# A two-layer diffusion backbone: the second layer's image tiles ahead of its context tiles, sums one tile later, and a reordered beginning

### What is the reference?

```python
hx = modulate(rms_norm(x, g_pre_mix), sh1x, sc1x)        # shift and scale from silu(c) @ w_ada + b_ada
hc = modulate(rms_norm(ctx, g_pre_mix), sh1c, sc1c)
px = hx @ w_in                                           # [kv 288 | q 384 | b | c | u | fourier 512 each | gates 3072]
pc = hc @ w_in            # layer 0;  layer 1: only hc @ w_in[:, :288], keys and values
# attention, short convolution, Fourier mixing; gated sum @ w_out; residual
x = x + g1x * rms_norm(yx, g_post_mix)
x = x + g2x * rms_norm(moe(modulate(rms_norm(x, g_pre_ffn), sh2x, sc2x)), g_post_ffn)   # 32 experts, top 4
# ctx in the same way, in layer 0
```

### What was edited?

Three things. In layer 1 the image tiles are transposed, modulated and projected (kv, q) by themselves (`hx`), the context tiles (`hc`) are transposed after q, and their kv follows the tiles of b; the updates of tiles 2 and 3 from layer 0 stand inside layer 1's program, and PSUM banks are shifted so that the early tiles use those that the experts' sums leave first. In layer 0's branch stage each conditioning sum comes one y tile later. At the beginning of layer 0, the products `ada` and `pick` and the transposes have another order, two picks share one bank and one finish, and the kv chains take the chunks in the order 0, 4, 1, 5, ..., waiting for each by itself.

```diff
+BY_TURNS = [0, 4, 1, 5, 2, 6, 3, 7]
...
-        if 2 <= n <= 16 and n % 2 == 0:
-            return [(1, ORDER[n // 2 - 1])]
-        if 17 <= n <= 20:
-            return [(1, ORDER[n - 9])]
+        if 3 <= n <= 17 and n % 2:
+            return [(1, ORDER[(n - 3) // 2])]
+        if 18 <= n <= 21:
+            return [(1, ORDER[n - 10])]
...
+            g.shift = -len(g.emptied_at) % BANKS
+            by_half = [("act", "act", "dve", "dve")[j] for j in range(4)]
+            first = [(by_half[j], "hx", j) for j in range(4)] + [("act", "kv", n) for n in range(2)] + [("act", "q", n) for n in range(act)]
+            first += [(by_half[j], "hc", j) for j in range(4)] + [("act", "b", n) for n in range(4)] + [("act", "kv", n) for n in (2, 3)]
...
-                in_item("2", "c", ("psum", (l, "h", 1, KC - 1)))
+                in_item("2", "c", ("psum", (l, "hc", 3)))
...
# ScalarE
-                modulate(1)
-                wait_emptied(act_e, l, "h", 1, 3)
-                wait_emptied(act_e, l, "h", 1, KC - 1)
+                else:
+                    modulate_half("hx", 0)
+                    add_square(2)
+                    add_square(3)
+                    next_square(2)
+                    next_square(3)
+                    wait_emptied(act_e, l, "hx", 1)
+                    wait_emptied(act_e, l, "hx", 3)
...
                 split_in(1)
-                root(4, 8 + act)
+                if l == 0:
+                    root(4, 8 + act)
+                else:
+                    modulate_half("hc", 1)
                 for i, (name, f) in enumerate(IN_TILES):
+                    if l and i == 4:
+                        take_kv(2)
+                        take_kv(3)
+                        root(4, 8 + act)
...
# TensorE
-                    for a in range(4):
-                        ada(a)
-                        if a:
-                            pick(a - 1)
+                    ada(0)
+                    ada(1)
+                    pick(0)
+                    pick(1)
+                    ada(2)
...
-                        if l == 0 and n == 1 and k == 4:
+                        if l == 0 and k == 4:
+                            ada(3)
+                            pick(2)
                             pick(3)
...
+                def transpose_half(name, t0):
+
+                    pe.wait_ge(xn_ready[l], t0 + 2)
+                    for j in range(4):
+                        dst = group(l, name, j)
+                        for i in range(2):
+                            for t in range(2):
+                                cols = xn[:, t0 + t, :].rearrange("p (q k) -> p k q", k=KC)[:, 2 * j + i, :]
+                                ins = nc.tensor.transpose(dst[:, SEQ * i + P * t:SEQ * i + P * t + P], cols, ident[:, :])
+                        ins.then_inc(psum_full, 1)
+
+                def kv(t):
+
                     dst = group(l, "kv", t)
                     w = arrived(l, "kv")
-                    if t == 0:
-                        wait_emptied(pe, l, "h", 1, 3)
-                        wait_emptied(pe, l, "h", 1, KC - 1)
-                    chain(dst[:, 0:KV_END], [(hT[:, k, tile(t)], w[:, k, :]) for k in range(KC)]).then_inc(psum_full, 1)
+                    for i, k in enumerate(BY_TURNS):
+                        if l and t % 2 == 0:
+                            wait_emptied(pe, l, "hc" if t else "hx", k // 2)
+                        elif t == 0:
+                            wait_emptied(pe, l, "h", 1, k)
+                        ins = nc.tensor.matmul(dst[:, 0:KV_END], hT[:, k, tile(t)], w[:, k, :], start=i == 0, stop=i == KC - 1)
+                    ins.then_inc(psum_full, 1)
+
+                if l == 0:
+                    transpose_h(1, NTILE)
+                else:
+                    transpose_half("hx", 0)
+                    pe.wait_ge(combined, 2)
+                for t in range(act):
+                    kv(t)
+                if l:
+                    pe.wait_ge(x_updated[0], 2 * NTILE)
                 for t in range(act):
                     dst = group(l, "q", t)
...
+                if l:
+                    transpose_half("hc", 2)
 
                 for i, (name, f) in enumerate(IN_TILES):
+                    if l and i == 4:
+                        kv(2)
+                        kv(3)
...
# VectorE
                     finish_pick(0)
                     first_norm(2)
+                    first_norm(3)
                     stage_chunk(2)
+                    stage_chunk(3)
                     finish_pick(1)
-                    first_norm(3)
-                    stage_chunk(3)
-                    finish_pick(2)
-                    finish_pick(3)
...
-                modulate(1)
-                if l == 0:
+                if l:
+                    modulate_half("hx", 0)
+                    add_experts(2)
+                    add_experts(3)
+                    next_norm(2)
+                    next_norm(3)
+                else:
+                    modulate(1)
...
+                if l:
+                    modulate_half("hc", 1)
+                    for f in range(4):
+                        wait_full(dve, l, "b", f)
+                        split_in(f + 2)
                 mean_square(NTILE + act, [(4, 8, KVR), (8, 8 + act, QR)])
...
                     next_norm(0)
                     add_experts(1)
-                    add_experts(2)
                     next_norm(1)
-                    add_experts(3)
-                    next_norm(2)
-                    next_norm(3)
```

More of the change, by code:

```diff
@@ L53, in __init__ @@
         self.at, self.count, self.emptied_at = {}, {"act": 0, "dve": 0}, []
+        self.shift, self.bank_at = 0, {}
     def add(self, owner, *key):
         self.at[key] = len(self.emptied_at)
+        self.bank_at[key] = (len(self.emptied_at) + self.shift) % BANKS
         self.count[owner] += 1
@@ L119, in plan @@
         if l == 0:
-            for a in range(4):
+            for a in range(3):
                 g.add("dve", "ada", a)
-                if a:
[L123 to L130, removed]
+                if a == 1:
+                    g.add("dve", "pick", 0)
+        if l == 0:
+            for k in range(KC):
+                if k == 4:
+                    g.add("dve", "ada", 3)
+                    g.add("dve", "pick", 1)
+                g.add("act" if k < 4 else "dve", l, "h", 1, k)
+            first = [("act", "kv", n) for n in range(NTILE)] + [("act", "q", n) for n in range(act)] + [("act", "b", n) for n in range(4)]
+        else:
[3 more added lines that the diff above has]
+            first += [(by_half[j], "hc", j) for j in range(4)] + [("act", "b", n) for n in range(4)] + [("act", "kv", n) for n in (2, 3)]
+        for owner, name, n in first:
+            add(owner, name, n)
+        for name, owner in (("c", "act"), ("u", "dve"), ("f", "act")):
+            for n in range(4):
                 add(owner, name, n)
@@ L445, in bank @@
         def bank(*key):
-            b = G.at[key] % BANKS
+            b = G.bank_at[key]
             return ps[:, 512 * b:512 * b + 512]
@@ L608, in wait_modulation @@
             if l == 0 and n == 1:
-                wait_emptied(eng, "pick", 3)
+                wait_emptied(eng, "pick", 1)
             else:
@@ L924, in modulate, with modulate_half @@
                         ins.then_inc(emptied["act"], 1)
-                modulate(1)
-                wait_emptied(act_e, l, "h", 1, 3)
-                wait_emptied(act_e, l, "h", 1, KC - 1)
+                def modulate_half(name, s):
+                    wait_modulation(act_e, l, 1)
+                    for j in range(2):
+                        wait_full(act_e, l, name, j)
+                        for i in range(2):
+                            k = 2 * j + i
+                            ins = nc.scalar.activation(hT[:, k, SEQ * s:SEQ * s + SEQ], bank(l, name, j)[:, SEQ * i:SEQ * i + SEQ],
+                                                       ACT.Identity, scale=scaleT[l][0][:, s, k:k + 1], bias=shiftT[l][0][:, s, k:k + 1])
+                        ins.then_inc(emptied["act"], 1)
+                if l == 0:
+                    modulate(1)
+                    wait_emptied(act_e, l, "h", 1, 3)
+                    wait_emptied(act_e, l, "h", 1, KC - 1)
+                else:
[6 more added lines that the diff above has]
+                    wait_emptied(act_e, l, "hx", 3)
                 for k in range(KC):
@@ L936, in split_in, with take_kv @@
                         nc.scalar.activation(in_hi(i), in_columns(act_e, l, i), ACT.Copy).then_inc(w_hi_ready[l], 1)
-                for t in range(NTILE):
+                def take_kv(t):
                     wait_full(act_e, l, "kv", t)
@@ L941, in _ @@
                     nc.scalar.activation(kvlat[:, t, :], bank(l, "kv", t)[:, 0:KV_END], ACT.Copy).then_inc(emptied["act"], 1)
+                for t in range(act):
+                    take_kv(t)
                 for t in range(act):
```

(66 more changed lines are left out.)

### What does the profiler show before the change?

The page is one execution under the profiler, slowest core; times in us unless marked ns, Lnnn a source line. Parts: engine busy times, 40 slices in busy tenths (PEclk is TensorE's granted clock), DMA queues, the critical chain, the costliest instruction groups (busy, mean ns, idle before and its releaser), DMA issues.

```text
span 1670.7 us, 22672 instructions
## 1 busy us (share of the span) xinstructions
PE 1509.5 (90%) x7546; PEld 1057.6 (63%) x7546; DVE 918.2 (55%) x1579; ACT 600.2 (36%) x1034; POOL 352.3 (21%) x495
## 2 busy tenths in 40 slices
PE   5999999899988988999999987999899898888786
PEld 2677575677756755677776645776898664444442
DVE  1676779868885364777777734447566521101113
ACT  1322225423323433556665614334545411111111
POOL 3000000001112002555565520000011034333321
PEclk8999999999999989999999999999999899989898
DMA  9743330355576063899999973302345669999993
GB/s 330 265 151 130 126 141 11 101 202 177 176 276 229 1 254 129 315 363 361 364 370 369 357 245 129 126 29 101 121 158 221 248 254 413 416 414 415 416 382 145
DMA packets 122998, 393.88 MB, mean 236 GB/s; under 512 B 15556, under 2 KB 20116, under 8 KB 103472
## 3 DMA queue, kind: packets, MB, share of 16 engines
q1 hardware_dynamic: 104128, 359.42, 57.0%
q0 software_dynamic: 17440, 30.31, 5.2%
q10 hardware_dynamic: 1360, 3.23, 0.5%
HBM read 389.65 MB, written 30.50 MB: 251 GB/s over the span
## 4 chain that ended last, share of the span: by engine, by line
PE 66%; DMA 15%; DVE 13%; issue 3%; ACT 2%; SPq 1%; POOL 0%; POOLq 0%; DVEq 0%; ACTq 0%
PE ps L1217 12%; DMA ring<-in_w_up_e 10%; PE ps L1577 6%; PE ps L1555 4%; PE ps L1417 3%; PE ps L1540 3%; PE ps L1542 3%; PE ps L1541 3%; PE ps L1419 3%; PE ps L1418 3%; DVE Grow L1720 2%; PE ps L1313 2%; PE ps L1315 2%; PE ps L1314 2%; PE ps L1529 2%
## 5 line engine op out<-in xcount | busy, mean ns | idle before, releaser
L1555 PE MATMUL ps<-ring,oT_b 128*64 128x256 f32 x1152 | 155.1, 430 | 43.6 <-DMA ring<-in_w_up_e 43.6
L2082 DVE TENSOR_TENSOR ring_lo<-ring,m_lo 128x1024 fp32r<-128x1024 f32 x128 | 156.2, 1223 | 13.1 <-ACT m_lo L1099 3.7
L1555 PEld LDWEIGHTS ps<-ring,oT_b 128*64 128x64 f32 x1152 | 94.3, 154 | 96.0 <-DMA ring<-in_w_up_e 33.3
L1099 ACT ACTIVATE m_lo<-ring 128x1024 fp32r<-128x1024 f32 x128 | 135.7, 1062 | 41.8 <-PE ps L1542 31.5
L1417 PE MATMUL ps<-ring_lo,w_hi 128*128 128x512 f32 (+1 forms) x384 | 131.8, 343 | 4.7 <-DVE ring_lo L1908 4.6
L1720 DVE SCALAR_TENSOR_TENSOR Grow<-ring,small,Grow 128x512 f32<-128x512 f32 x182 | 131.1, 749 | 3.8
L2114 DVE TENSOR_TENSOR head<-ps,head 128x128 f32<-128x128 f32 (+1 forms) x68 | 23.9, 351 | 197.1 <-ACT head L1126 197.1
L1418 PE MATMUL ps<-h_lo,w_hi 128*128 128x512 f32 (+1 forms) x384 | 130.0, 339 | 0.0
L798 POOL TENSOR_TENSOR qkv<-qkv,head 128x512 f32<-128x512 f32 (+1 forms) x32 | 36.0, 1125 | 426.2 <-DVE head L1940 426.2
L843 POOL DMA_INDIRECT y_rows<-bT,small x68 | 99.2, 1459 | 27.3 <-issue 27.3
L1540 PE MATMUL ps<-m_lo,oT_lo 128*128 128x512 f32 x256 | 103.2, 403 | 0.0
(11 more groups left out here) (324 smaller groups left out, 3323.3 us busy)
## 6 DMA issues: line engine op xcount, KB each, us to landing
ring<-in_w_gate_e SPq DMA_DIRECT2D x68, 1024.0 KB, 9.8
ring<-in_w_up_e SPq DMA_DIRECT2D x68, 1024.0 KB, 13.6
ring<-in_w_ada SPq DMA_DIRECT2D x34, 1024.0 KB, 5.3
qkv<-in_w_down_e SPq DMA_DIRECT2D x34, 1024.0 KB, 9.3
ring<-in_w_in SPq DMA_DIRECT2D x13, 2048.0 KB, 10.2
cT<-in_w_down_e SPq DMA_DIRECT2D x17, 1024.0 KB, 9.4
fT<-in_w_down_e SPq DMA_DIRECT2D x17, 1024.0 KB, 10.9
qkv<-in_w_in SPq DMA_DIRECT2D x7, 2048.0 KB, 10.6
```

Source lines behind the costliest of these rows:

```text
L1099: nc.scalar.activation(pair(e_hi, j), pair(gu[u], j), ACT.Copy).then_inc(e_hi_ready, 1)
L1555: ins = nc.tensor.matmul(ps[64 * f:64 * f + 64, o:o + 256], xk, w, start=k == 0, stop=k == KC - 1, skip_group_check=True)
L2082: V.tensor_tensor(pair(gu_lo[u], j), pair(gu[u], j), pair(e_hi, j).bitcast(f32), ALU.subtract).then_inc(e_lo_ready, 1)
```

### How fast was the old version?

| | before |
|---|---|
| time, median of 3 | 1675.83 us (1674.41 to 1680.99) |
| profiled execution: time, span | 1672.44 us, 1670.7 us |
| PE busy (TensorE matmuls) | 1509.5 us, 90% |
| DVE busy (VectorE) | 918.2 us, 55% |
| ACT busy (ScalarE) | 600.2 us, 36% |
| chain that ended last | PE 66%, DMA 15%, DVE 13%, issue 3%, ACT 2% |

### What did the forecast say?

The kernel was taken as mostly bound by TensorE, which waits in the three places changed. Beginning 5 us, boundary 11.5 and sums 3.5 made 20 us off 1675.83: 1656 us, range 1649 to 1665.

### What happened to the run time?

Faster: a run takes 1.6% less time than it did.

The changed kernel takes 1649.83 us (median of 4 runs, 1648.69 to 1651.32) against 1676.47 us for the kernel before (4 runs, 1674.41 to 1680.99). The ratio is 0.9838, 95% interval 0.9816 to 0.9860: 1.6% faster, 26.6 us between the medians. Of the two profiled executions, before was at the low end of its runs (1672.44 us) and after took 1648.69 us, so the two traces explain 23.9 us of span (1670.7 to 1646.8), not all of the 26.6.

The account below looks back on a forecast made before the run.

Parts of the forecast that it names:

- The boundary: Between layers 0 and 1: image transposes start near 1012 us and the projection near 1015 instead of 1027.83; 11.5 us gained.
- Its doubts: Layer boundary: q's wait, context transposes costing half of 5.38 us again within h_lo's gap, later-freed weights; 11.5 kept from 13 us.
- q waiting on the context tiles' updates: Layer boundary: the query part waits for the context updates running on VectorE, costing perhaps 1 us.
- the input weights whose buffers are freed later: Layer boundary: the third input weight slot is freed later, costing perhaps 1 us of wait.
- The sums: Branch stage: TensorE waits 4.7 us for VectorE's pieces; one tile later most of it vanishes, 3.5 us gained.
- The beginning: Start of layer 0: the first projection starts at about 43.5 us instead of 48.62; 5 us gained.
- The end moves along: End of layer 1, DMA-bound: later weights load as buffers come free, so it moves along; no separate size.
- The strongest other way: Layer 1: context modulation and splits delay b and u projections, weights arrive late, gain lost; 1678 us, no own chance given.

### Why was the prediction right, and which terms were off?

The forecast was 1656 us, between 1649 and 1665, and the kernel took 1649.83: the right way, by more than forecast (26.6 us between the medians for 20), and 0.8 us inside the lower bound. Three terms were added up, for the layer boundary, for the conditioning sums and for the beginning, and their errors went both ways: by the runs with one part alone the first two gave 4.3 and 6.2 us more than forecast, the third 1.5 less. That the total stayed inside the range is in part luck. The main cause of the measured gain is that TensorE no longer stands at the layer boundary for the context tiles: with the boundary alone changed the kernel took 1661.14 us against 1676.93, 15.8 us less (11.4 to 20.3), more than half of the whole; with the image tiles made to wait for the context tiles again, all else changed as it is, it took 1660.27 us, 10.4 more than the changed kernel, and TensorE's wait ahead of the image transposes was 9.39 us instead of 0.27. The sums alone gave 9.7 us (6.9 to 12.4) and the beginning alone 3.5 (1.2 to 5.9); the three add to 29.0, within the whole change's 23.5 to 30.8.

**The boundary, forecast at 11.5 us: right in its mechanism, a little low.** The forecast had the first projection 12.8 us earlier relative to the experts' sums (1027.83 to about 1015); it came 12.5 us earlier (33.2 us after the first product-form sum before, 20.7 after). Its doubts took 1.5 us in all off 13. Two of them, priced at 1 us each, did not come true. One was q waiting on the context tiles' updates: the updates ended at 1012.83 and q started at 1012.91, right behind kv, though with only some 0.2 us to spare. The other was the input weights whose buffers are freed later: no wait for them shows. The weights of c were requested at 1025.28 and first used at 1045.17, and those of u and f were requested at 1045.58, with the four tiles of c, some 12 us of products, still ahead of them. The waits on split weights and `h_lo` fell from 4.5 us to 1.4, counting the one behind the copy of b's first tile. The forecast had only the 1.7 us behind `h_lo`, which the context transposes now fill; the 1.4 us ahead of b's third tile went because VectorE now makes the split weights before the norms of kv and q and not behind them. The forecast also left out the clock: without the long pause the transposes ran 1.4 us faster. In the pair of traces the boundary gave 13.8 us, and TensorE's waits there fell by 13.6.

**The sums, forecast at 3.5 us: the term that was mis-sized.** "In the branch stage TensorE waits 4.7 us for VectorE's pieces" was read from a window that ended at 480 us; the sums run on to 505, and over all of the stage the same wait is 9.2 us, with the longest, 4.0 us, at 494. With the sums alone moved one tile later every one of these waits is gone, and the kernel took 9.7 us less (6.9 to 12.4). TensorE is busy for 210 of the 220 us from 305 to 525, so most of such a wait comes back: 7.4 us in that stage in the trace with the sums alone, of which 1.2 are busy time (before, TensorE ran at a granted clock of 0.50 to 0.69 from 495 to 498 us, behind the longest wait). What did not come back is 2.4 us at 483 us: ScalarE had waited 7.2 us there for gate weights and now waits 9.1, and TensorE's wait behind it grew from 0.6 to 3.0 us.

**The beginning, forecast at 5 us: right where it acts, in part by luck, and then lost in part.** The first projection was forecast at about 43.5 us and started at 43.41, 5.2 us earlier. The forecast had counted 16 transposes ahead of it, where the trace has 32, in two groups of 16. Of what was gained, 1.7 us came from TensorE's clock at the last conditioning product (1.92 us instead of 3.58), which the forecast did not have, and 0.95 us went the other way because the weights landed later. The step that failed is that this lead reaches the end. It shrank to 1.7 us by the first branch product at 308.8, since TensorE's granted clock was 0.50 from 296 to 306 us, where the kernel before had 1.00: the last products of attention took 1.97 us instead of 1.08, and a gate product with its 24 matmuls 8.2 us instead of 5.6. With the beginning alone changed the same stretch is at 0.50 again, and by the measured times the kernel gained 3.5 us (1.2 to 5.9) of a lead of 5.7. In that run's trace the 1.8 us left behind the stretch are gone by the end of layer 0; how much of them reaches the end as a rule stays open.

**The end moves along: right.** The lead is 24.4 us at the latents' transposes and 23.9 us at the end, through the last stage in which TensorE waits 41.9 us for experts' weights (43.6 before). That stage passed the lead on, and its first load of experts' weights was requested 24.3 us earlier (1264.48 against 1288.83), as the last product of the stage before it was done.

**The strongest other way did not happen.** It had the context half's modulation and the weights' splits hold up the later tiles in ScalarE's and VectorE's in-order programs. TensorE's only waits between the image transposes and the end of the input projections add up to 1.4 us, 0.4 of them behind the copy of b's first tile.

### What carries over to other kernels?

When an engine that is otherwise always busy stands for several inputs, look at which of them it can use first: here two of four tiles were enough for 8.3 us of products, and the other two were updated beside them without holding TensorE up; with the wait for all four put back alone, the kernel lost 10.4 of its 26.6 us. The Trainium skill, "Perfetto Trace Analysis", section "Optimization Strategy", says to find the gaps on the engine in question and the semaphore that each waits on, and then to make that dependency start sooner; the boundary agrees, where a gap of 8.2 us became 0.3 and the stretch 13.8 us shorter. Before a wait is priced, add it up over the whole stage: a window that left out the stage's end gave 4.7 us for 9.2. And a lead from one place should be followed through the trace to the end, since a part of it can be paid back somewhere that the change does not touch.

### What was not expected of the hardware?

TensorE ran at the lower of its two levels of clock (granted 0.50, 1.2 GHz) from about 296 to 306 us in the changed kernel, and at the upper level (2.4 GHz) at the same work before. Ahead of it, at the end of attention, TensorE works in short pieces with pauses in every kernel (2.79 us busy of 6 in the changed kernel, 1.96 of 6 in the kernel before, where the same work ran at the upper level). The changed kernel's stretches, with the busy time of each engine (PE first), then granted clock, DMA share and GB/s:

```profile
294.00:300.00 6.00, 2.79 (x12) 1.25 (x12) 3.19 (x9) 3.57 (x6) 1.39 (x2) 0.66 0.04 4
300.00:306.00 6.00, 5.41 (x13) 4.28 (x14) 4.59 (x7) 2.70 (x4) 0.11 (x1) 0.50 1.02 332
306.00:309.00 3.00, 3.00 (x14) 2.43 (x13) 0.00 (x0) 0.01 (x1) 0.00 (x0) 0.96 0.10 36
```

In the stretch to 300 us the clock falls (1.00 until about 296 us, 0.50 from there), it stays at 0.50 while TensorE is busy again, and it is back from 306 us on. The gate product there took 8.2 to 8.3 us in the three profiled kernels with the new beginning (the whole change, the beginning alone, the image tiles held back) and 5.5 to 5.6 us in the three with the old one (before, sums alone, boundary alone). The work and the pauses are the same in both groups, only some 5 us apart in time: the kernel before and the changed one both wait 2.5, 2.3 and 1.7 us there for the same three things. The last conditioning product at the beginning divides the same six kernels the other way, 1.92 us with the new beginning and 3.58 to 3.64 with the old one. Whether it is this shift that decides on the level, and why, stays open: one profile of each kernel was taken, and no run moved this stretch alone. The Trainium skill, "TensorE: Matmul & The Clock Gate", section "What's actually happening", says that a gate sets the clock by how busy the engine was recently, and that the default is the throttled state. The two levels and the fall at a broken-up stretch agree with that; that the same pauses cost the clock in one group and not in the other, no rule read from these traces foretells.
